# Order of the lag products and of the output transposes in an S5 stage

**Profile.** One profiled execution on the slowest core, in us unless ns is written; L12 is line 12 of the kernel. 1 busy time (PEld: TensorE's weight loads), 2 busy tenths in 40 slices (PEclk: granted clock), 3 DMA queues, 4 the chain that ended last, 5 costly groups with the idle time before them and its releaser, 6 DMA issues.

```text
span 2432.9 us, 39656 instructions
## 1 busy us (share of the span) xinstructions
PE 2186.4 (90%) x15634; PEld 1577.5 (65%) x15634; DVE 1340.6 (55%) x2356; ACT 782.7 (32%) x1430; POOL 581.2 (24%) x1099
## 2 busy tenths in 40 slices
PE   4998887689999999999989958999987999999997
PEld 4876666455555555555555536778776778888774
DVE  1166565447996444444469956888875323333344
ACT  1334442222111444433400044454444422222323
POOL 0453111110112888888501002111100000000000
PEclk8999899799999999999999978999999999999998
DMA  7221333222443121111124424887875223333220
GB/s 284 97 86 61 114 134 124 107 85 69 173 169 125 42 72 48 48 61 55 46 98 169 167 76 143 264 244 239 263 246 164 88 95 95 96 96 97 94 78 35
DMA packets 105002, 294.58 MB, mean 121 GB/s; under 512 B 12401, under 2 KB 49521, under 8 KB 96241
## 3 DMA queue, kind: packets, MB, share of 16 engines
q1 hardware_dynamic: 92464, 227.02, 28.5%
q0 software_dynamic: 12352, 65.02, 7.3%
HBM read 225.01 MB, written 66.98 MB: 120 GB/s over the span
## 4 chain that ended last, share of the span: by engine, by line
PE 79%; ACT 6%; DVE 6%; DMA 3%; SPq 3%; issue 3%; POOL 0%; ACTq 0%; DVEq 0%; POOLq 0%
PE psum L412 29%; PE psum L1617 9%; PE psum L2263 7%; PE psum L2010 4%; PE psum L2045 4%; PE psum L2389 3%; SPq L2905 2%; PE psum L2021 2%; PE psum L322 2%; PE psum L970 2%; PE psum L2088 2%; PE psum L2081 2%; DMA lag_m<-lags 2%; PE psum L2034 2%; PE psum L530 1%
## 5 line engine op out<-in xcount | busy, mean ns | idle before, releaser
L412 PE MATMUL psum<-split,w_split 128*128 128x512 f32 x1920 | 440.6, 392 | 11.4 <-DVE split L430 6.0
L412 PEld LDWEIGHTS psum<-split,w_split 128*128 128x128 f32 x1920 | 363.5, 189 | 88.6 <-DVE split L430 6.5
L394 DVE TENSOR_TENSOR w_split<-ring,w_split 128x512 fp32r<-128x512 f32 x192 | 132.9, 692 | 339.3 <-ACT w_split L389 339.0
L1836 POOL TENSOR_TENSOR h<-h 128x8 f32<-128x8 f32 (+6 forms) x672 | 276.8, 412 | 52.8
L389 ACT ACTIVATE w_split<-ring 128x512 fp32r<-128x512 f32 x192 | 121.3, 632 | 364.2 <-PE psum L412 360.9
L1617 PE MATMUL psum<-h,ring 128*128 128x256 f32 (+1 forms) x640 | 210.2, 491 | 0.9 <-DVE h L1598 0.9
L2389 PE MATMUL psum<-h,u_w 128*128 128x256 f32 (+1 forms) x768 | 152.4, 353 | 31.3 <-DVE h L2349 30.8
L1617 PEld LDWEIGHTS psum<-h,ring 128*128 128x128 f32 x640 | 123.7, 194 | 85.7 <-issue 75.8
L2263 PE MATMUL psum<-gate,ring 128*128 128x512 f32 (+1 forms) x512 | 165.4, 486 | 1.2 <-issue 1.2
L2389 PEld LDWEIGHTS psum<-h,u_w 128*128 128x128 f32 x768 | 122.4, 197 | 49.1 <-ACT h L2334 25.8
L2263 PEld LDWEIGHTS psum<-gate,ring 128*128 128x128 f32 x512 | 97.2, 190 | 69.3 <-issue 62.7
(11 more groups left out here) (394 smaller groups left out, 3572.7 us busy)
## 6 DMA issues: line engine op xcount, KB each, us to landing
ring<-in_s_glu SPq DMA_DIRECT2D x64, 512.0 KB, 3.5
ring<-in_w_mod SPq DMA_DIRECT2D x48, 512.0 KB, 5.3
made_c_pow<-area POOLq DMA_DIRECT2D x16, 1152.0 KB, 5.2
c_pow<-made_c_pow SPq DMA_DIRECT2D x16, 1152.0 KB, 5.4
made_b_pow<-area POOLq DMA_DIRECT2D x16, 1024.0 KB, 4.8
ring<-in_s_in SPq DMA_DIRECT2D x32, 512.0 KB, 6.4
b_pow<-made_b_pow SPq DMA_DIRECT2D x16, 1024.0 KB, 10.4
ring<-in_w_in SPq DMA_DIRECT2D x29, 512.0 KB, 3.5
```

The lines of the kernel that those rows point to most:

```text
L394: nc.vector.tensor_tensor(rounded(buffer(u, 1)), source(u), buffer(u, 0), ALU.subtract).then_inc(dve_done, 1)
L412: ins = nc.tensor.matmul(out, rounded(buffer(u, w)[:, ks]), values(x, k), start=(first and k == 0 and n == 0), stop=(last and k == UNIT_K ...
L1836: nc.gpsimd.tensor_tensor(o, a, b, op).then_inc(pool_done, 1)
```

**Old kernel.**

| what | value |
|---|---|
| median of 3 runs | 2434.63 us (2432.49 to 2438.68) |
| profiled execution: time, span | 2434.63 us, 2432.9 us |
| mean granted TensorE clock, share of full | 0.958 |
| TensorE matmul busy, whole span | 2186.4 us (90%) |
| VectorE / ScalarE / GpSimd busy, whole span | 55% / 32% / 24% |
| TensorE busy, 1588 to 1611 us (about one tile) | 22.04 of 23.00 us |
| VectorE / ScalarE busy, 1588 to 1611 us | 19.18 / 11.04 us |

**Reference program.**

```python
def _s5_direction(u_ctx, u_lat, lam, dt, bmat, cmat):
    lam_dt = lam * dt[:, None]
    lam_bar = jnp.exp(lam_dt)
    b_bar = ((lam_bar - 1.0) / lam)[..., None] * bmat
    powers = jnp.exp(lam_dt[None] * jnp.arange(1, S5_CHUNK + 1, dtype=jnp.float32)[:, None, None])

    def step(h, u_chunk):
        bu = jnp.einsum('btgs,gps->btgp', u_chunk.astype(jnp.complex64), b_bar)
        a = jnp.broadcast_to(lam_bar, bu.shape)
        _, xs = lax.associative_scan(_ssm_combine, (a, bu), axis=1)
        xs = xs + powers[None] * h[:, None]
        y = jnp.einsum('btgp,gsp->btgs', xs, cmat).real
        return xs[:, -1], y
...
y_l, y_c = dsk * ul, dsk * uc          # then += y of each direction
y = jax.nn.gelu(y)                     # then GLU and the output projection
```

**Modification.** The lag products of `y_pe` come first in each accumulation, and the products of x_in behind them; the wait for the loaded `lag_m` moves with them. `y_turn_pe` writes the eight transposes to bank 2, which `turn_pe` uses too, and the Gelu reads that bank; so `y_turn_pe` waits for ScalarE's copy of the last transposed powers, and the `turn_pe` that follows waits for the Gelu, where before the first `y_pe` of a tile did. `lags_pe` moves behind `x_pe` and `turn_pe` of its pair.

```diff
--- before.py
+++ after.py
@@ -2475,6 +2475,8 @@
             pe.wait_ge(*ready(b_pow_ready, m))
             if n >= 1:
                 pe.wait_ge(*at("s5", "b_pow_t", n - 1))
+            if pair == 2 and m > 0:
+                pe.wait_ge(*at("s5", "yT", m - 1))
             for d in range(2):
                 for ri in range(2):
                     j = 2 * d + ri
@@ -2571,19 +2573,17 @@
             pe.wait_ge(*at("s5", "x_in", n))
             if n >= 1:
                 pe.wait_ge(*at("s5", "y_tm", n - 1))
-            if pair == 0 and m > 0:
-                pe.wait_ge(*at("s5", "yT", m - 1))
+            if pair == 0:
+                pe.wait_ge(lags_moved[2 + m % 2], 16 * 8 * (m // 2 + 1))
             cp = c_pow[:, m % 2, :, :, :, :]
             out = [psum[0:C_LAT, 5 + 2 * e, 0:P] for e in range(2)]
+            for e in range(2):
+                nc.tensor.matmul(out[e], u_t[:, m % 2, 2 * pair + e, C_CTX:C_ALL], lag_m[:, m % 2, 2 * pair + e, :], start=True, stop=False)
             for d, lo in ((0, 1), (1, 0)):
                 for ri in range(2):
                     for e in range(2):
-                        nc.tensor.matmul(out[e], x_in[half(e), n % 2, d, ri, :], cp[half(e), ri, 2 * pair + d, lo:lo + STEP, :],
-                                         start=(d == 0 and ri == 0), stop=False)
-            if pair == 0:
-                pe.wait_ge(lags_moved[2 + m % 2], 16 * 8 * (m // 2 + 1))
-            for e in range(2):
-                ins = nc.tensor.matmul(out[e], u_t[:, m % 2, 2 * pair + e, C_CTX:C_ALL], lag_m[:, m % 2, 2 * pair + e, :], start=False, stop=True)
+                        ins = nc.tensor.matmul(out[e], x_in[half(e), n % 2, d, ri, :], cp[half(e), ri, 2 * pair + d, lo:lo + STEP, :],
+                                               start=False, stop=(d == 1 and ri == 1))
             ins.then_inc(pe_done, 1)
             pe_count.up("s5", "y", n)
 
@@ -2600,9 +2600,9 @@
 
         def y_turn_pe(pe, m):
             pe.wait_ge(*at("s5", "y_tm", TILE_PAIRS * (m + 1) - 1))
+            pe.wait_ge(*at("s5", "b_pow_t", min(TILE_PAIRS * (m + 1) + 1, PAIRS - 1)))
             for s in range(STEP):
-                a = P + (s % 4) * C_LAT
-                ins = nc.tensor.transpose(bank(5 + 2 * (s // 4), a, a + C_LAT), y_tm[0:C_LAT, s, :], mask("ident")[0:C_LAT, 0:C_LAT])
+                ins = nc.tensor.transpose(bank(2, s * C_LAT, (s + 1) * C_LAT), y_tm[0:C_LAT, s, :], mask("ident")[0:C_LAT, 0:C_LAT])
             ins.then_inc(pe_done, 1)
             pe_count.up("s5", "y_turned", m)
 
@@ -2610,8 +2610,7 @@
             act.wait_ge(*at("s5", "y_turned", m))
             if m >= 2:
                 act.wait_ge(y_stored[m % 2], 16 * (m // 2))
-            nc.scalar.activation(y_out[:, m % 2, :].rearrange("p (b t) -> p b t", b=2), psum[:, 5:8:2, P:P + T // 2],
-                                 ACT.Gelu_apprx_tanh).then_inc(act_done, 1)
+            nc.scalar.activation(y_out[:, m % 2, :], bank(2), ACT.Gelu_apprx_tanh).then_inc(act_done, 1)
             act.wait_ge(act_done, act_count.up("s5", "yT", m))
 
 
@@ -2630,12 +2629,12 @@
             for m in range(KE):
                 for pair in range(TILE_PAIRS):
                     n = m * TILE_PAIRS + pair
-                    if pair == 2:
-                        lags_pe(pe, m + 1)
                     x_pe(pe, n + 1)
                     if pair == 0 and m > 0:
                         y_turn_pe(pe, m - 1)
                     turn_pe(pe, n + 2)
+                    if pair == 2:
+                        lags_pe(pe, m + 1)
                     for k in TOKENS[pair]:
                         u_project_pe(pe, m + 2, k)
                     y_pe(pe, n)
```

**Outcome.** New time over old: 1.0120, so slower.

| | before | after |
|---|---|---|
| median | 2434.47 us (2432.49 to 2438.68, 4 runs) | 2465.39 us (2460.31 to 2466.27, 4 runs) |
| profiled execution: time, span | 2434.63, 2432.9 us | 2468.18, 2466.4 us |

The ratio is 1.0120, with a 95% interval of 1.0101 to 1.0140: 30.9 us slower.

The account below looks back on a forecast made before the run. TensorE was taken as nearly full, its only long stop the first pair's wait for lag_m, whose landing the change doesn't move. Exposed x_in products, perhaps a later last lag store: 2434.6 plus 17.5 is 2452 us, range 2442 to 2460.

Parts of the forecast that it names:

- The products of x_in no longer fill the wait for lag_m: First pair of each tile: the wait grows by 1.09 us, repaid after landing; 1.0 to 1.3 us, 16 times, 16 to 21 us.
- The Gelu in the shared bank costs nothing: Transposes stand behind the Gelu (0.58 us) in the shared bank, but before the same lag_m landing, so no cost.
- the 2.0 us that were counted: Room at the first pair before lag_m lands, taken to hide the transposes' delay behind the Gelu.
- the sum ended at the first pair: Loss counted at each tile's first pair, 16 to 21 us, plus perhaps 1.4 us in the last tile; none at later pairs.
- a chance of a gain of 0.35 us a pair: Strongest other way: x_in products last hand over more smoothly, 64 pairs win 0.35 us each, about 2430 us; faster given 0.06.
- the forecast sum of 17.5: Total loss in us added to 2434.6 for the forecast 2452 us, with no gain set against it.
- 1.4 us were forecast for the later lag store: Last tile only, with no u to store: the lag store itself is on the chain and may lose some 1.4 us.

**Why the direction and the main mechanism held and the size did not.**

The main cause of the 30.9 us is the order of the products in `y_pe`: made alone on the kernel before, it cost 24.3 us (ratio 1.0100, 1.0085 to 1.0115), and with it alone taken back, the changed kernel was where the kernel before is (0.9999, 0.9990 to 1.0008).

- **The products of x_in no longer fill the wait for lag_m.** This was predicted, at 1.0 to 1.3 us for each of 16 tiles, 16 to 21 us. It held. In the chain, `x_pe` is through 2.59 us after the landing of lag_m, 1.35 us before the change. With the lag products first at the first pair of each tile alone, the kernel was 17.4 us slower. With lag_m loaded ahead of the store of u, the order cost 12.3 us in place of 24.3.
- **The Gelu in the shared bank costs nothing** was predicted, because the delay falls ahead of the landing. It held in the time: with the output transposes in bank 2 and the next tile's lag matrix made later, but the old order, the kernel took 2436.89 us, 2437.54 before. The room was smaller there than the 2.0 us that were counted, which hold for the new order only: from the second to the twelfth tile the 1.1 us behind the Gelu replaced the whole wait for lag_m, and a tile took 22.79 us, 22.70 before. With the new order the Gelu's 0.84 us and the 1.2 us behind them fill the 2.0 us.
- **The step that failed: the sum ended at the first pair.** Pairs 1 to 3 were left out of the sum, and the hand-over from the x_in products to the next work appeared only as a chance of a gain of 0.35 us a pair. It is a loss. With the lag products first at those three pairs alone the kernel was 7.5 us slower (1.0033, 1.0019 to 1.0046), 0.16 us a pair. The weight loads show it: a stop of 0.17 us where the 128x64 lag products go over to the 64x64 x_in products, and another where these go over to the 128x64 products of `x_pe`. Before, x_in went over to lag with one stop, and lag to `x_pe` without any. From `y_pe` to `turn_pe` a pair took 2.41 us, 2.26 before, and TensorE is busy 22.29 us in a tile, 21.67 before. The Trainium skill, page "TensorEngine Tiling (Array Packing)", section "Key Properties", says that a change of tiling mode drains the engine, and not a change of tile alone. The traces agree for the changes between 128x64 and 64x64, with 0.17 us at each; they show no such stop where the 128x64 products of `x_pe` go over to the 128x128 transposes. With these 7.5 us the forecast sum of 17.5 comes to 25.0, so these pairs alone don't make up the 30.9; the rest lies in the clock and the last tiles, below, as far as it is known.
- **The granted clock was left out too.** It was 1.00 in the first fourteen tiles before, but in the profiled execution after it fell in some. The windows after, around the first pairs of the first two tiles (stretch, length, busy us of PE, PEld, DVE, ACT and POOL, granted clock, DMA share, GB/s):

```profile
1498.00:1500.00 2.00, 0.32 (x3) 0.35 (x4) 1.93 (x5) 0.00 (x0) 0.13 (x1) 1.00 0.40 108
1500.00:1502.00 2.00, 2.00 (x27) 1.50 (x27) 1.04 (x6) 0.39 (x2) 0.00 (x0) 0.76 0.49 146
1502.00:1504.00 2.00, 2.00 (x17) 1.78 (x16) 0.89 (x2) 1.86 (x5) 0.00 (x0) 0.50 0.86 247
...
1520.00:1522.00 2.00, 0.00 (x0) 0.00 (x0) 1.93 (x8) 1.88 (x2) 0.00 (x0) 0.88 0.63 184
1522.00:1524.00 2.00, 1.95 (x8) 1.89 (x9) 1.93 (x5) 0.78 (x2) 0.00 (x0) 0.50 0.54 137
```

  TensorE stood still for most of a window (busy 0.32 and 0.00 of 2.00 us), and just behind it ran at half clock, 1.2 GHz. The first of these stops is the wait ahead of the lag products. The second is the wait for the Gelu (2.40 us ahead of the weight load at 1522.02), in which ScalarE spends 1.28 us on a table load for the first Gelu; in the other tiles that wait is 0.84 us. The stretch 1500 to 1800 us, in the kernel before, after, and with the order alone:

```profile
1500.00:1800.00 300.00, 285.91 (x3262) 239.60 (x3263) 247.49 (x610) 147.19 (x358) 42.04 (x38) 1.00 0.79 245
```

```profile
1500.00:1800.00 300.00, 274.52 (x3016) 223.30 (x3015) 224.83 (x559) 135.55 (x329) 45.23 (x35) 0.98 0.72 223
```

```profile
1500.00:1800.00 300.00, 273.13 (x3024) 224.59 (x3025) 228.85 (x563) 138.30 (x332) 40.35 (x35) 0.98 0.73 225
```

  The eighth tile of the kernel after, whose clock fell behind a wait ahead of its lag products, took 26.00 us, a steady one 24.30. Over the first and the eighth tile together TensorE was busy 4.3 us longer than in two tiles at full clock; with the order alone three tiles had such a fall, 1.5 us of busy time each. That the longer stops bring the clock down is read from these rows and not shown: no run kept TensorE busy through them, and with the old order and bank 2 a stop of 2.64 us for the first Gelu was followed by full clock.
- **The last tiles.** 1.4 us were forecast for the later lag store. From the lag products of the fifteenth tile to the first product of the next stage the profiled execution took 42.69 us (1846.61 to 1889.30) against 36.68 (1819.19 to 1855.87), 6.0 us more, and the store of lags is not in that chain any more; the chain goes by VectorE's states and TensorE at a lower clock (0.84 in 1820 to 1888 us, 0.95 in 1793 to 1856 before). With bank 2 and the later making of the lag matrix but the old order this stretch took 40.00 us, so part of it may not be the order's. This is one execution of each. The two executions differ by 33.5 us in span: 28.1 us arise in the first fourteen tiles, these 6.0 in the last two.
- **What stays open:** the whole change was 30.9 us slower, its order alone 24.3. The intervals of the two ratios overlap (1.0101 to 1.0140, 1.0085 to 1.0115), so it isn't settled whether bank 2 and the later making of the lag matrix add something once the order is new. The traces point that way: in a tile at full clock TensorE is busy 22.29 us after and 22.02 with the order alone, and such a tile took 24.40 us against 24.22 on average. With the order alone the products that make the next tile's lag matrix still stand between x_in and `x_pe` at one pair; moved behind `x_pe` and `turn_pe`, they leave one change of shape more. No run tested that move by itself with the new order.

**What to carry to other kernels.**

In an accumulation, the product whose operand arrives last goes last: what is ready ahead of it fills the wait, and turned round it is paid behind the landing, here 17.4 us in 16 tiles. Where products of different array shapes alternate, put equal shapes next to each other, read from the trace which changes stop the engine, and count them at every repetition, not only where the wait is: 0.16 us at each of 48 pairs was 7.5 us. A new wait ahead of an older and later one costs nothing up to the length of the older one: with the old order, 12.1 us behind the Gelu took the place of 11.2 us behind a load, and nothing was left to hide more.

**What was not expected of the hardware.**

A change of the products' shape between 128x64 and 64x64 showed a stop of 0.17 us before the weight load; a change from 128x64 to 128x128 showed none. TensorE's granted clock fell to 0.50 right behind a standstill of 2.06 us ahead of the lag products in the first and the eighth tile and of 2.40 us behind the Gelu between the first and the second, and behind others it did not: the wait ahead of 1600.09 us was 1.50 us and that ahead of 1822.09 us 2.20 us, both followed by full clock. A store of the small lags was followed by its dependent loads, which wait for it to land, only 7.1 us after its issue, also with the other store out of the way.
